# Token sums ahead of the last matmuls, and a new order of small work at the sub-layer boundaries of a two-layer encoder step

### What does this kernel compute?

```python
def block(x, c, p, pos, st):
    mod = jax.nn.silu(c) @ p['w_ada'] + p['b_ada']
    sh1, sc1, g1, sh2, sc2, g2 = [t[:, None, :] for t in jnp.split(mod, 6, axis=-1)]
    h = rms_norm(x, p['g_pre_mix']) * (1 + sc1) + sh1
    ...
    x = x + g1 * rms_norm(merged @ p['w_out'], p['g_post_mix'])
    h2 = rms_norm(x, p['g_pre_ffn']) * (1 + sc2) + sh2
    gate, up = jnp.split(h2 @ p['w_ffn_in'], 2, axis=-1)
    f = (jax.nn.silu(gate) * up) @ p['w_ffn_out']
    x = x + g2 * rms_norm(f, p['g_post_ffn'])
    return x, (C, n, m, new_k, new_v, v_norm)
```

### What was edited?

The sums over tiles 0 to 6 of the projection's output (`early_sums`) are issued inside the last group, `wo7` or `fo1_7`, ahead of its last products; those of the last tile stay behind (`late_sums`). The first adaLN block behind the mixer is issued ahead of the late sums, the second between them and the spread of rstd1. VectorE reads the first two scaled tiles' factor from PSUM rather than from ScalarE's copy, and takes those two products and the first add before the reciprocal for rstd2. ScalarE's copy of rstd1 waits for these two products. ScalarE no longer runs a one-element Silu behind the mixer boundary. A chunk of FFN output weights holds 6 and 5 blocks in place of 5 and 6, and one chunk of the second layer's start goes to another buffer.

```diff
--- before.py
+++ after.py
@@ -24,7 +24,7 @@
 C_Q, C_K, C_V, C_MO, C_IF, C_SU, C_SV, C_WQ, C_WK, C_WV, C_GL = (
     0, 512, 1024, 1536, 2048, 2056, 2568, 3080, 3592, 3720, 3848)
 BLOCKS = (11, 11)
-KSPLIT = 5
+KSPLIT = 6
 SLOT = 8 * 136
 NEG = -1.0e30
 ML_SCALE, SW_SCALE = 128 ** -0.5, 64 ** -0.5
@@ -178,7 +178,7 @@
 
 def ffn_order(l):
     lm, (a, b) = IN_P1[l]
-    out = ["p1s", "p1t", "p1b", mod(lm, a), "n2b", mod(lm, b)]
+    out = [mod(lm, a), "p1s", "p1t", mod(lm, b), "p1b", "n2b"]
     for c, nb in enumerate(BLOCKS):
         for i in range(2 * nb):
             out += [f"fi{c}_{i}"] + after(l, f"fi{c}_{i}")
@@ -245,7 +245,7 @@
 def extras(l, p):
 
     if p <= 4:
-        return (3, 4) if l and p < 4 else (2, 3, 4)
+        return (3, 4) if l else (2, 3, 4)
     if P_WO <= p <= P_FFN + 4:
         return (2, 3, 4)
     if p >= NCH - 16 and l < DEPTH - 1:
@@ -264,8 +264,6 @@
                 for s in fresh:
                     last[s] = -1 if fresh[s] is None else fresh[s]
                     first[s] = fresh[s]
-            if (l, p) == (1, 4):
-                last[2] = first[2] = NCH - 1
             s = min((0, 1) + extras(l, p), key=lambda x: (last[x], x))
             out[l, p], prior[l, p] = s, first.pop(s) if s in first else last[s]
             last[s] = l * NCH + p
@@ -398,7 +396,7 @@
             s = SLOT_OF[l, pos]
             if s < 2:
                 pair = HI[s], LO[s]
-            elif (l == 0 and pos >= NCH - 16) or (l == 1 and pos <= 4 and s > 2):
+            elif (l == 0 and pos >= NCH - 16) or (l == 1 and pos <= 4):
                 pair = HA[s], LA[s]
             else:
                 pair = HX[s], LX[s]
@@ -454,6 +452,7 @@
         u_ready = event("u_ready", 2)
         root2_ready = event("root2_ready", 2)
         rstd2_ready = event("rstd2_ready", 2)
+        r1_used = event("r1_used", 2)
         merged2 = event("merged2", 8, 2)
         var_ready = event("var_ready", 1)
         dev_ready = event("dev_ready", 1)
@@ -871,26 +870,30 @@
                     pe.matmul(unit(l, name)[:, 512:576], RC[64:128, j, 4:5].to_broadcast([64, 128]), IDN[64:128, 64:128],
                               start=True, stop=True).then_inc(done_by(name), 1)
 
-                def sums(p):
-
-                    j, tile = 8 * (p == "p2"), "fo1_7" if p == "p2" else "wo7"
+                def early_sums(p):
+
                     pe.wait_ge(unit_of(l, p + "s"), empty(l, p + "s"))
                     pe.wait_ge(unit_of(l, p + "q6"), read(l, p + "q6"))
                     token_sums(p + "s", 0, ACC[:, 0, :], True, False)
-                    pe.wait_ge(osq_ready, nth(osq_ready, l, j + 7))
-                    token_sums(p + "s", 0, SQ[:, 0, :], False, True).then_inc(done_by(p + "s"), 1)
                     if (l, p + "t") in G:
                         pe.wait_ge(unit_of(l, p + "t"), empty(l, p + "t"))
                         token_sums(p + "t", 0, ACC[:, 1, :], True, False)
                         token_sums(p + "t", 8, ACC[:, 2, :], False, False)
+
+                def late_sums(p, part=None):
+
+                    j, tile = 8 * (p == "p2"), "fo1_7" if p == "p2" else "wo7"
+                    pe.wait_ge(osq_ready, nth(osq_ready, l, j + 7))
+                    token_sums(p + "s", 0, SQ[:, 0, :], False, True).then_inc(done_by(p + "s"), 1)
+                    if (l, p + "t") in G:
                         pe.wait_ge(gsq_ready, nth(gsq_ready, l, j + 7))
                         token_sums(p + "t", 8, SQ[:, 1, :], False, True)
                         pe.wait_ge(unit_of(l, tile), read(l, tile))
                         token_sums(p + "t", 0, TS[:, 1, :], False, True).then_inc(done_by(p + "t"), 1)
-                    if (l, p + "b") in G:
-                        pe.wait_ge(unit_of(l, p + "s"), read(l, p + "s"))
-                        spread(p + "b", 0)
-
+                    if part is not None:
+                        modulate(*part)
+                    pe.wait_ge(unit_of(l, p + "s"), read(l, p + "s"))
+                    spread(p + "b", 0)
 
 
                 def modulate(lm, a):
@@ -1287,13 +1290,13 @@
                 stream(["wo0", "wo1"], P_WO, 8, order=MERGED)
                 run_begins("wo2", P_WO + 2)
                 for i in range(2, 8):
-                    feature_group(f"wo{i}", P_WO + i, 8, 128, 0, *HM, lead=True)
+                    feature_group(f"wo{i}", P_WO + i, 8, 128, 0, *HM, lead=True,
+                                  between=(7, lambda: early_sums("p1")) if i == 7 else None)
                 lm, fill = IN_P1[l]
-                sums("p1")
                 modulate(lm, fill[0])
+                late_sums("p1", (lm, fill[1]))
                 pe.wait_ge(rstd2_ready, nth(rstd2_ready, l, 1))
                 spread("n2b", 1)
-                modulate(lm, fill[1])
 
                 pos, j0 = P_FFN, 0
                 for c, nb in enumerate(BLOCKS):
@@ -1316,10 +1319,11 @@
                     gm = tuple((lambda k, h, lo=lo: y_tile(lo, k)[:, h * HALF:(h + 1) * HALF]) for lo in (False, True))
                     run_begins(f"fo{c}_0", pos)
                     for i in range(8):
-                        out_group(f"fo{c}_{i}", pos + 2 * i, nb, *gm, moving=(gl_ready, j0) if i == 0 else None)
+                        out_group(f"fo{c}_{i}", pos + 2 * i, nb, *gm, moving=(gl_ready, j0) if i == 0 else None,
+                                  between=(9, lambda: early_sums("p2")) if (c, i) == (1, 7) else None)
                     pos += 16
                     j0 += nb
-                sums("p2")
+                late_sums("p2")
 
 
             pe.wait_ge(x_ready, nth(x_ready, DEPTH, 7))
@@ -1360,7 +1364,7 @@
                     sqrt(RC[:, 0, :], unit(l, nm)[:, 0:5], root1_ready)
 
                 def copy_r1(p):
-                    act.wait_ge(done_by(p + "b"), done(l, p + "b"))
+                    act.wait_ge(r1_used, nth(r1_used, l, p == "p2"))
                     act.activation(R1, unit(l, p + "b")[:, 0:T], ACT.Copy).then_inc(unit_of(l, p + "b"), 1)
 
                 def roots2(l2, j):
@@ -1412,8 +1416,6 @@
                            .then_inc(hh_ready, 1)
                         if k == 0 and (l, first) != (0, 0):
                             copy_r2(l, "n2b" if first else "n1b")
-                            if first:
-                                modulation_tile(IN_P1[l][0], IN_P1[l][1][1])
 
                 def modulation_tile(lm, a):
 
@@ -1664,12 +1666,12 @@
                 for k in range(8):
                     post_tile("p1", k)
                 lm, fill = IN_P1[l]
+                modulation_tile(lm, fill[0])
                 roots("p1")
                 roots2(l, 1)
+                modulation_tile(lm, fill[1])
                 copy_r1("p1")
-                modulation_tile(lm, fill[0])
                 h_hi(8, 3)
-                act.activation(SCRATCH[:, 2:3], ONES[:, 0:1], ACT.Silu)
 
                 j0 = 0
                 for c, nb in enumerate(BLOCKS):
@@ -1862,29 +1864,43 @@
 
                 def scaled(p, k):
 
-                    dve.wait_ge(unit_of(l, p + "b"), read(l, p + "b"))
-                    tt(OMID[:, k, :], OMID[:, k, :], R1, ALU.mult).then_inc(dve_step, step())
-
-                def added(k):
+                    nm = p + "b"
+                    if k < 2:
+                        dve.wait_ge(done_by(nm), done(l, nm))
+                        r = unit(l, nm)[:, 0:T]
+                    else:
+                        dve.wait_ge(unit_of(l, nm), read(l, nm))
+                        r = R1
+                    m = tt(OMID[:, k, :], OMID[:, k, :], r, ALU.mult)
+                    if k == 1:
+                        m.then_inc(r1_used, 1)
+                    else:
+                        m.then_inc(dve_step, step())
+
+                def added(p, k):
 
                     dve.wait_ge(dve_step, step.all())
+                    if k == 1:
+                        dve.wait_ge(r1_used, nth(r1_used, l, p == "p2"))
                     tt(X[:, k, :], X[:, k, :], OMID[:, k, :], ALU.add).then_inc(x_ready, 1)
 
                 def boundary(p, w):
 
                     rstd1(p)
                     new_sums(p)
+                    scaled(p, 0)
+                    scaled(p, 1)
+                    added(p, 0)
                     rstd2(w)
-                    scaled(p, 0)
-                    added(0)
+                    added(p, 1)
                     for k in range(8):
                         hs(w, k)
-                        if k < 7:
-                            scaled(p, k + 1)
+                        if k < 6:
+                            scaled(p, k + 2)
                         if k:
                             lo(w, k - 1)
-                        if k < 7:
-                            added(k + 1)
+                        if k < 6:
+                            added(p, k + 2)
                     lo(w, 7)
 
                 lh = l
@@ -2296,9 +2312,13 @@
                     boundary("p2", 0)
                 else:
```

(8 more changed lines are left out.)

### Where does the old version spend its time?

The page is one execution under the profiler, slowest core; times in us unless marked ns, Lnnn a source line. Parts: engine busy times, 40 slices in busy tenths (PEclk is TensorE's granted clock), DMA queues, the critical chain, the costliest instruction groups (busy, mean ns, idle before and its releaser), DMA issues.

```text
span 2211.8 us, 38090 instructions
## 1 busy us (share of the span) xinstructions
PE 2138.4 (97%) x16863; PEld 2061.2 (93%) x16863; DVE 711.3 (32%) x1217; ACT 398.9 (18%) x882; POOL 1233.8 (56%) x604
## 2 busy tenths in 40 slices
PE   4999999999999999999999999999999999999996
PEld 3899898999999999999999989889999999999996
DVE  4332456522245110011453245662215621001113
ACT  1211214211132010011221121331103211001111
POOL 2344444567762666666744544446676267667662
PEclk8999999999999999999989999999999899999998
DMA  8755331223352442442321252222234122222221
GB/s 273 239 163 63 55 85 52 67 77 91 91 170 77 147 149 73 141 131 77 89 75 39 73 62 75 60 58 79 77 100 158 40 77 73 77 86 81 81 72 64
DMA packets 319684, 211.05 MB, mean 95 GB/s; under 512 B 12528, under 2 KB 292512, under 8 KB 319392
## 3 DMA queue, kind: packets, MB, share of 16 engines
q1 hardware_dynamic: 312928, 205.13, 33.2%
q10 hardware_dynamic: 6592, 3.48, 0.6%
HBM read 203.80 MB, written 4.07 MB: 94 GB/s over the span
## 4 chain that ended last, share of the span: by engine, by line
PE 91%; POOL 4%; DVE 2%; issue 1%; DMA 1%; ACT 1%; ACTq 1%; SPq 0%; POOLq 0%; DVEq 0%
PE ps L776 62%; PE ps L801 9%; PE ps L821 4%; POOL lo L731 2%; PE ps L904 2%; PE ps L827 2%; POOL hi L728 2%; PE ps L861 1%; PE ps L843 1%; PE ps L1211 1%; PE ps L1041 1%; PE ps L1170 1%; PE ps L1187 1%; PE ps L1056 1%; PE ps L869 1%
## 5 line engine op out<-in xcount | busy, mean ns | idle before, releaser
L728 POOL TENSOR_TENSOR hi<-raw,consts 128x1024 fp32r<-128x1024 f32 (+2 forms) x260 | 466.6, 1795 | 871.6 <-PE ps L776 546.7
L731 POOL TENSOR_TENSOR lo<-raw,hi 128x1024 fp32r<-128x1024 f32 (+2 forms) x260 | 603.3, 2321 | 20.4
L776 PE MATMUL ps<-h_hi,hi 128*128 128x288 f32 x2752 | 596.7, 298 | 0.0
L776 PE MATMUL ps<-h_lo,hi 128*128 128x288 f32 x2752 | 589.5, 296 | 1.9 <-issue 1.9
L776 PE MATMUL ps<-h_hi,lo 128*128 128x288 f32 x2752 | 589.9, 296 | 0.0
L776 PEld LDWEIGHTS ps<-h_hi,hi 128*128 128x128 f32 x2752 | 442.7, 189 | 7.2 <-issue 5.3
L776 PEld LDWEIGHTS ps<-h_lo,hi 128*128 128x128 f32 x2752 | 443.7, 189 | 2.1 <-issue 2.1
L776 PEld LDWEIGHTS ps<-h_hi,lo 128*128 128x128 f32 x2752 | 444.0, 189 | 0.0
L1729 DVE TENSOR_TENSOR tmp<-sq,ps 128x576 f32<-128x576 f32 x44 | 33.2, 754 | 584.5 <-PE ps L776 576.5
L801 PE MATMUL ps<-y_hi,hi 128*128 128x288 f32 x616 | 134.4, 300 | 11.0 <-POOL lo L731 11.0
L801 PE MATMUL ps<-y_hi,lo 128*128 128x288 f32 x616 | 131.4, 295 | 0.0
(11 more groups left out here) (313 smaller groups left out, 2850.4 us busy)
## 6 DMA issues: line engine op xcount, KB each, us to landing
raw<-in_w_in SPq DMA_DIRECT2D x108, 512.0 KB
ada<-in_w_ada SPq DMA_DIRECT2D x24, 2048.0 KB, 8.9
raw<-in_w_ffn_in SPq DMA_DIRECT2D x88, 512.0 KB
raw<-in_w_ffn_out SPq DMA_DIRECT2D x32, 384.0 KB
raw<-in_w_ffn_out SPq DMA_DIRECT2D x32, 320.0 KB
raw<-in_w_out SPq DMA_DIRECT2D x16, 512.0 KB
raw<-in_w_br_mlstm SPq DMA_DIRECT2D x8, 512.0 KB
raw<-in_w_br_swa SPq DMA_DIRECT2D x8, 512.0 KB
```

Of the source, the lines that this page charges most:

```text
L728: pool.tensor_tensor(hi, RAW[s][:, 0:size], ONES[:, 0:1].to_broadcast([128, size]), ALU.mult).then_inc(chunk_hi, 1)
L731: pool.tensor_tensor(lo, RAW[s][:, 0:size], hi.bitcast(f32), ALU.subtract).then_inc(chunk_split, 1)
L776: m = pe.matmul(o[:, h, :], a[:, k, c0:c0 + 128], mv(k, h), start=(k == 0 and begins), stop=(k == nk - 1 and a is wl))
```

### What were the times without the change?

| | |
|---|---|
| time, median of 3 runs | 2213.57 us (2213.02 to 2214.82) |
| profiled execution: its time | 2213.57 us |
| its span in the trace | 2211.8 us |
| TensorE busy | 2138.4 us (97%), 16863 matmuls |
| VectorE busy | 711.3 us (32%) |
| ScalarE busy | 398.9 us (18%) |
| GpSimd busy | 1233.8 us (56%) |
| mean granted TensorE clock | 0.978 |
| chain that ended last | PE 91%, POOL 4%, DVE 2%, issue, DMA, ACT and ACTq 1% each |

### What happened to the run time?

New time over old: 1.013, so slower.

The changed kernel takes 2243.57 us (median of 4, 2240.43 to 2243.87) against 2213.3 us (2210.68 to 2214.82): a ratio of 1.013 over all runs of the two, 95% interval 1.0118 to 1.0142 (these two medians alone give 1.0137). It is slower by 30 us. The profiled execution took 2246.09 us, the longest of its runs, with a span of 2244.3 us.

What follows compares the result with a forecast made beforehand. TensorE was taken to bound the kernel nearly everywhere. About +1.5 us at each of two mixer boundaries, +3 at the FFN boundary, +0.5 at the end and 0 for the split summed to +6.5 us: 2219.5 us, range 2211 to 2227.

Steps and rivals of the forecast that it cites:

- a credit of 3.3 us per mixer boundary: Mixer boundaries: some 3.3 us taken off each because the adaLN blocks may hold the clock up under late sums and first spread.
- the second block, put at 2.3 us: Mixer boundaries: the second adaLN block, now before the spread of rstd1 and formerly in VectorE's shadow, adds 2.3 us each.
- +1.5 us was forecast for each: Each mixer boundary: +2.3 for the second block and +2.5 idle, less some 3.3 us for the clock, about +1.5, twice.
- The idle time behind VectorE's two products and add: After the first spread: VectorE's three operations, 0.76 us each, precede the reciprocal, leaving TensorE idle about 2.5 us.
- the thirty sums: Boundaries: thirty sums, 3.4 us, move ahead of the last products of wo7 and fo1_7, still on TensorE's path.
- +3 us was forecast: First layer's FFN boundary: 2.5 us between the spreads, late sums waiting for ScalarE, no block lifting the clock: about +3.
- +0.5 us was forecast: Kernel's end: ten sums no longer hide (+1.2), first products need no copy (-0.65): +0.5 us.
- The ten sums: Kernel's end: ten sums no longer hide, +1.2 us.
- the copy dropped out: Kernel's end: the first products need no copy, -0.65 us.
- The 6/5 split at about 0: FFN output weight chunks: the split swaps one wait on GpSimd for another, about 0.
- The way to a faster kernel: All three boundaries at full clock: sums and spreads save over 5 us each time, about 2208 us; faster by over 0.2%: 0.17.

### Why was the prediction wrong?

The main cause of the 30 us is the new order at the three sub-layer boundaries, with two small parts of the change that open waits of their own. The order is that VectorE takes two products and an add ahead of the reciprocal which the second spread waits for, and that TensorE runs the second adaLN block ahead of the first spread. Putting back VectorE's order alone brought the ratio from 1.013 to 1.0097, putting back the place of the second adaLN block alone to 1.0085, putting back the weight chunk's buffer and the one-element Silu to 1.0091; all four together to 1.0022, beside 1.0145 for the whole change on the same chip.

- **The direction was right, the size was not.** Slower by about 6 us was forecast, with 2227 us as the upper end; 2243.57 us were measured. Three steps of the sum failed: a credit of 3.3 us per mixer boundary for a clock that the blocks hold up, where about 1.8 us were lost instead; the second block, put at 2.3 us, which took 3.64 us; and two parts of the change put at nothing, which cost 0.39%. The FFN boundary was sized at half of what it lost without them.
- **Two parts of the change were left out of the sum.** The prediction spoke neither of the dropped one-element Silu nor of the chunk's new buffer. The Silu had its table loaded behind the boundary, while TensorE was still in the stream; without it the load, 1.28 us in the trace, stands ahead of the first real Silu, and TensorE waits 1.4 us for that Silu's PSUM unit, in each layer. The Trainium skill, "ScalarE: Activation LUTs", section "What ACT_TABLE_LOAD costs", puts the load at 1283 ns and a drain of 1380 ns beside it. The trace agrees on the load, 1.28 us; a drain of that length is not seen in it, as the Silu began right behind the load, on an engine that had been idle for 9.35 us before. The chunk's buffer was free early before the change, and GpSimd split the chunk at 1132.51 us, ahead of the stream that begins at 1145.06 us; with the new buffer it could split the chunk only at the end of that stream, and TensorE stood for 3.74 us and then ran 96 matmuls that began at half clock, 15.33 us in place of 12.98 us. With both parts put back these 96 matmuls took 12.98 us and followed the stream without a wait, the table load was gone from the path, and the ratio fell by 0.39%.
- **The mixer boundaries: +1.5 us was forecast for each, the trace has +9.0 and +8.9 us.** The idle time behind VectorE's two products and add was sized right: 2.5 us was said, 2.28 us measured. The second block was sized at 2.3 us; ahead of the first spread it took 3.64 us, since it ran at the half clock. The 3.3 us of credit for a clock that the blocks hold up came only in part: the late sums took 4.2 us where they took 6.6 us at the half clock with the thirty sums put back behind the last products, but the first spread gained only 0.1 us, the second lost 0.5 us, and the stream, which had begun at the full clock, spent its first 7.1 us at a granted clock of 0.55, 2.5 us more. What is left of the 9.0 us without the block (3.6), the idle time (2.3) and the Silu (1.3) is a loss of 1.8 us. The prediction took the clock as a gain and left out what the same gaps take from the work behind them.
- **The FFN boundary: +3 us was forecast, the trace has +11.9 us.** Of these 6.1 us lie ahead of the stream: 2.28 us of waiting for the reciprocal, and 3.7 us until the sums are complete, behind thirty sums and twelve products that no longer overlap ScalarE's work on the last tile, with the last products near the half clock too. The place of the sums by itself is the smaller part: with it kept and the four parts undone this boundary was 1.6 us above the kernel before. The other 5.8 us are the chunk, which the prediction had no term for.
- **The end: +0.5 us was forecast, it is about 1.2 us shorter.** The ten sums took 1.0 us as said and the copy dropped out as said, but the spread there ran at a faster clock, 1.37 us in place of 2.08 us, which was not forecast and is luck here, and a wait of 0.38 us for GpSimd in the last group was gone.
- **The 6/5 split at about 0 stands:** TensorE's waits for GpSimd in those groups went from 11.0 us in 25 to 10.0 us in 20.
- **The way to a faster kernel, a clock at the full level through all boundaries, did not come about:** the granted clock of the profiled run fell from 0.978 to 0.968. "TensorE: Matmul & The Clock Gate" in the Trainium skill, Part 1, has two levels of this clock, 2.4 and 1.2 GHz, and says that the number of slow matmuls at a kernel's start varies from run to run. The traces agree in the middle of a kernel too: in two traces of the changed kernel the 96 matmuls behind the wait for the chunk took 15.33 and 14.95 us. Moving the thirty sums back behind the last products made one mixer boundary 3.1 us longer and the other 3.5 us shorter, at a ratio of 1.0128, not to be told from the change whole. So the place of these sums is not the main cause, and a credit on the clock is worth little until it is measured.
- **Open:** the 0.22% (0.12 to 0.33) that stays when the four parts are undone.

### What carries over to other kernels?

Before moving filler work, follow the chain that releases the next phase across all engines in program order: work that ran in the shadow of another engine is dear once it stands ahead of what that engine waits for, and one engine's reordering (VectorE's products ahead of a reciprocal) can idle another. Price every line of a diff, the small ones first: a table preload that costs nothing where it stands and a buffer that happens to be free made 0.39% of 1.3% here. A gap on TensorE has two prices, the gap and the slow matmuls behind it.

### What was not expected of the hardware?

The second price: behind a wait of 2.28 us, a spread of 2.3 us and a wait of 2.02 us, a stream ran its first 7.1 us of dense matmuls at a granted clock of 0.55, and behind 3.74 us of waiting 96 matmuls took 15.33 us in place of 12.98 us. The place of one small block decided the first of these: with the second adaLN block alone put back into the wait of 2.02 us, and the wait of 2.28 us still there, the stream began at the full clock, 0.53 us for its first pair in place of 0.85 us. The FFN boundary of the first layer has no such block, and its stream began at half clock in the kernel before as well, 0.85 us for the first pair; so the half clock at the start of that stream is no part of the loss.
